# A decoder layer on eight cores: the first two key units are multiplied with the un-normalised input, and the layer norm is applied to their results

## The chip, the cores and the metric

The kernel runs on the 8 NeuronCores of one Trainium2 chip, as one program per core. A core has a matrix engine (PE, with a separate row for its weight loads, PEld), a vector engine (DVE), a scalar engine (ACT), a general engine (POOL) and a queue engine (SP) that here issues every DMA. SBUF is the on-chip memory; PSUM has eight banks into which PE accumulates. The metric is the device time of the slowest core, in microseconds (us). Most executions of a kernel agree within a few tenths of a per cent.

## The reference

One decoder layer for 512 tokens of width 1024, in float32. Cut to what the change touches:

```python
f1 = swiglu(modulate(x, sh1, sc1), ffn1_w_in, ffn1_w_out)
x  = layer_norm(ALPHA * x + 0.5 * g1 * f1, ln1_g, ln1_b)      # the first norm
h  = modulate(x, sh2, sc2) @ w_mix_in
qa, kv_lat, qi, ki, wi, qb, kv6, gb, gm = split(h)            # kv6 = kc, vc, ks, vs, kw, vw
ya = dsa_mixer(qa, kv_lat, qi, ki, wi, ...)                   # indexer logits, top-k mask, attention
yb = nsa_mixer(qb, kv6, gb, ...)                              # compressed, selected, window attention
mix = (gate_a * (ya @ w_br_a) + gate_b * (yb @ w_br_b)) @ w_mix_out
x  = layer_norm(ALPHA * x + g2 * mix, ln2_g, ln2_b)
x  = layer_norm(ALPHA * x + 0.5 * g3 * swiglu(modulate(x, sh3, sc3), ...), ln3_g, ln3_b)
```

## The kernel before, in words

Every core computes the first feed-forward network and all keys and values for all 512 tokens, and queries, attention and everything behind it for its own 64 tokens. Activations lie transposed: the 1024 features are 8 chunks of 128 partitions, the tokens are 512 columns. The weights come as a stream of 192 units of 128x1024 floats (512 KB). SP issues them in order into a ring of 12 raw buffers; more raw buffers (`MORE_RAW`, `MORE_AT`) join the ring later, when what lay in their place is no longer needed. The function `buffers` works out which earlier unit must be done before a unit may be loaded into its slot.

For the key, value and feed-forward units the product is made from split operands. ACT rounds a weight unit to its high part (`w_hi`, line 879 through `hi_until`), DVE or POOL subtracts it from the raw unit for the low part (`w_lo`, lines 1174 and 476), and PE adds hi*hi, hi*lo and lo*hi (lines 523 to 525): 24 matmuls of 512 columns for a unit of 8 chunks. There are three such pairs of parts (`NSPLIT`), so the parts of a unit can be made when the unit three places ahead of it in the stream is done; `ahead(u)` is the call that makes the parts of the unit that follows u in u's buffer. Each engine runs its own list in the order in which it is written. Nothing is planned at run time, and an engine whose next instruction waits does nothing else.

The stages around the change:

* The last eight output units of the first feed-forward network, `("out", 2, c)`, have 18 matmuls each. For each c, ACT makes the high part of a unit ahead, DVE makes its low part, adds the unit's PSUM bank into `xa` (line 1296), ACT squares the new chunk (line 969), and DVE adds the chunk and its square to two running sums (lines 1301, 1307). PE may start unit c only when chunk c-2 has been added, as two banks alternate.
* The first norm. PE sums over partitions with a matrix of ones (lines 602, 606), so that mean and mean square lie in all partitions. ACT and DVE make 1/std over 128x512 (lines 1313 to 1316), POOL subtracts the mean from the 8 chunks (line 454), DVE multiplies each by 1/std (line 1321), ACT applies scale and shift (line 915) and makes `u_hi`, DVE makes `u_lo` (line 1223).
* PE multiplies units `small` (index keys, index weights and branch gates) and `lat` (the latent keys and values) chunk by chunk as the input becomes ready (lines 617 to 619), then `ks`, two index query units (`qi`, line 535), `kc`, small transposes, two pairs of query units (line 546), `vc`, two more pairs, `kw`, and then the four indexer logits (line 659). A logits matmul beyond the second waits for ACT's relu of an earlier one (line 1031).
* ACT copies each key unit out of PSUM (`kv_copy`). This call first runs `ahead(u)`: for `vc` that is the high part of `vw`, which waits until the raw unit `vw` has landed. The rotation of keys and queries runs on DVE.

Behind this stage come the gate units, `vs`, `vw`, the compression network, attention, the branch products, and the second feed-forward network on the core's own tokens, whose 66 units are the tail of the stream. Ten raw buffers of the tail (`"inputs"`) join the ring when `vw` has been multiplied.

Of the kernel before, what the change touches and what calls it, by code (L numbers as in the profile page):

```python
# [21 lines left out]
F32 = mybir.dt.float32  # L22
F32R = mybir.dt.float32r
# [6 lines left out]
P = 128  # L30
# [38 lines left out]
def stream_units():  # L69
# [25 lines left out]
for _u, _n in enumerate(NAMES):  # L95
# [4 lines left out]
POOL_LO = [U[("kv", n)] for n in ("kc", "vc", "vs", "vw")]  # L100
# [8 lines left out]
    "xa": (U[("kv", "small")] + RAW + 4, 4),  # L109
# [8 lines left out]
    "inputs": (156, 160, 164, 168, 172, 176, 180, 184, 64, 68),  # L118
    "sources": (112, 116, 120, 124),
    "tmp": (72, 76, 80, 84),  # L120
    "merged": (96,),
# [44 lines left out]
def decoder_layer(nc, x_t, c_row, w_ada_t, vecs, consts, rope_tab, small_w, ln_rows, stream, out):  # L166
    ctx = ExitStack()
    with ctx:
# [18 lines left out]
        causal_b = sb("causal_b", [P, S], BF16)  # L187
        wi = sb("wi", [T, NI])
# [18 lines left out]
        def at(name, kb, shape, dt=F32):  # L207
# [17 lines left out]
        roped = [at(f"roped{i}", 88 + 2 * i, [P, S]) for i in range(2)]  # L225
        kc = at("kc", 92, [P, S])
        vc = at("vc", 94, [P, S])
        cmp_in = [at(f"cmp_in{t}", 96 + 4 * t, [P, CL2, 2, CW]) for t in range(2)]
        strip = [at(f"strip{i}", 104 + 2 * i, [P, W]) for i in range(2)]
        us = at("us", 108, [P, DC, T])  # L230
        acc = at("acc", 110, [T, S])
        ki2 = at("ki2", 112, [P, S])
        kvl = at("kvl", 114, [P, S])
        kvsq = at("kvsq", 116, [P, S])
        v_t = [at(f"v_t{i}", 118 + 2 * i, [P, S]) for i in range(2)]
# [6 lines left out]
        ys = [at(f"ys{m}", 88 + m, [P, HC, T]) for m in range(2)]  # L242
        hid = at("hid", 92, [P, CHID])
        hid_k = at("hid_k", 94, [P, 2, 2 * CW])
        hid_v = at("hid_v", 94.5, [P, 2, 4, CW])
        kcmp = at("kcmp", 95.5, [P, 2 * CW])
        gates = [at("gate_b", 96, [P, W]), at("gate_a", 104, [P, W])]
# [13 lines left out]
        rows = at("rows", 88, [P, 4, W])  # L261
        gate_rows = at("gate_rows", 100, [P, 2, W])
        z = at("z", 108, [P, W])
        zsq = at("zsq", 110, [P, W])
# [29 lines left out]
        ub_ready, uh_ready, u_ready, t_ready, centred = (sem(n) for n in ("ub_ready", "uh_ready", "u_ready", "t_ready", "centred"))  # L294
# [3 lines left out]
        stats_done, mean_ready, mean2_ready, var_ready, std_ready = (  # L298
            sem(n) for n in ("stats_done", "mean_ready", "mean2_ready", "var_ready", "std_ready"))
# [57 lines left out]
        KV_BANK = {"small": 0, "lat": 1, "ks": 6, "kc": 0, "vc": 1, "kw": 6, "vs": 3, "vw": 0}  # L357
# [12 lines left out]
        def _(sp):  # L370
            def load_unit(u):
                v = BEFORE[u]
                if u == MORE_RAW["hidden"][0]:

                    sp.wait_ge(units_done, U[("kv", "small")])
                    sp.dma_start(cs_tab[:, :, :], rope_tab).then_inc(rope_loaded, 16)
                if u == MORE_RAW["xa"][0]:

                    sp.wait_ge(t_ready, DC)
                    sp.wait_ge(ub_ready, 2 * DC)  # L380
                    sp.wait_ge(res_ready, 1)
# [18 lines left out]
                if v is not None:  # L400

                    if v in SPLIT:
                        wait_lo(sp, v)
                    else:
                        sp.wait_ge(units_done, v + 1)
# [32 lines left out]
        def _(pool):  # L438
# [13 lines left out]
            pool.wait_ge(mean_ready, 1)  # L452
            for k in range(DC):
                tt(xa[:, k, :], xa[:, k, :], tmp[2][:, :], ALU.subtract).then_inc(centred, 1)  # L454


            pool.wait_ge(units_done, U[("kv", "small")])
            for t in range(2):
                nc.gpsimd.memset(cmp_in[t][:, :, :, :], 0.0).then_inc(cmp_zeroed, 1)

            def residual(p, x):

                g, b = (aff[:, 4 * p + n, :].unsqueeze(2).to_broadcast([P, DC, T]) for n in (2, 3))
                tt(res[:, :, :], x, g, ALU.mult).then_inc(res_scaled, 1)
                pool.wait_ge(res_scaled, p + 1)
                tt(res[:, :, :], res[:, :, :], b, ALU.add).then_inc(res_ready, 1)

            pool.wait_ge(t_ready, DC)
            residual(0, xa[:, :, OWN])
            pool.wait_ge(u_ready, 2 * DC)  # L470
            tt(us[:, :, :], u_hi[:, :, OWN].bitcast(F32), u_lo[:, :, OWN].bitcast(F32), ALU.add).then_inc(us_ready, 1)
# [6 lines left out]
            for n in ("kc", "vc", "vs"):  # L478
                unit_lo(U[("kv", n)])
# [26 lines left out]
        def _(pe):  # L506
# [73 lines left out]
            for g, js in enumerate(GROUPS):  # L580
# [9 lines left out]
                for c in range(DC):  # L590
# [6 lines left out]
                    if g == 2 and c == DC - 1:  # L597
                        for n in range(2):

                            pe.wait_ge(*((added_done, DC - 1) if n else (sum_ready, 1)))  # L600
                            pe.wait_ge(consts_ready, 8)
                            mm(bank[6 + n][:, :], ones_d[:, :], tmp[4 + n][:, :], start=True, stop=False)
            for n in range(2):
                pe.wait_ge(*((sq_done, DC) if n else (z_done, 3 * DC)))
                of = tmp[6 + (DC - 1) % 2] if n else xa[:, DC - 1, :]
                mm(bank[6 + n][:, :], ones_d[:, :], of[:, :] if n else of, start=False, stop=True).then_inc(stats_done, 1)


            pair = [U[("kv", "small")], U[("kv", "lat")]]
            for u in pair:  # L610
                wait_lo(pe, u)
            for k in range(DC):
                pe.wait_ge(u_ready, DC + k + 1)
                for i, u in enumerate(pair):
                    hi, lo = parts(u)
                    w = slice(k * P, (k + 1) * P)
                    mm(bank[i][:, :], hi[:, w], u_hi[:, k, :], start=k == 0, stop=False)  # L617
                    mm(bank[i][:, :], hi[:, w], u_lo[:, k, :], start=False, stop=False)  # L618
                    last = mm(bank[i][:, :], lo[:, w], u_hi[:, k, :], start=False, stop=k == DC - 1)  # L619
                    if k == DC - 1:  # L620
                        last.then_inc(units_done, 1)

            def kv_unit(name):
                unit(U[("kv", name)], bank[KV_BANK[name]], u_hi, u_lo)

# [15 lines left out]
            pe.wait_ge(kv_evac, KV_NTH["lat"])  # L641
            mm(bank[3][:, :], ones_r[:, :], kvsq[:, :], start=True, stop=True).then_inc(ms_done, 1)
# [19 lines left out]
            pe.wait_ge(kv_std, 1)  # L662
# [981 lines left out]
```

## Time and profile before

| what | us |
|---|---|
| three runs, median (lowest to highest) | 623.89 (622.03 to 624.31) |
| the profiled execution, device time | 621.58 |
| its span on the slowest core (core 0) | 619.7 |
| spans of the eight cores | 612.9 to 619.7 |
| PE busy, core 0 | 571.3 (92%) |
| DVE busy, core 0 | 337.1 (54%) |
| ACT busy, core 0 | 204.2 (33%) |
| mean granted PE clock, core 0 | 0.976 |

All times below are in the profiled execution of core 0, counted from the start of its span. Busy time of PE is modelled from pipelined matmuls. A float32 matmul that isn't split shows as two records. "idle before" in brackets is the time that an engine waited ahead of an instruction, and what ended it.

### The profile page before, as it was taken

How to read it: one execution, taken by the hardware profiler on the slowest of the kernel's cores; microseconds unless marked ns; L12 is line 12 of the kernel's file. 1: busy time of each engine (PE TensorE's matmuls, PEld its weight loads, DVE VectorE, ACT ScalarE, POOL GpSimd, SP SyncE). 2: the span in 40 equal slices, each digit the busy share in tenths (PEclk: the TensorE clock that was granted, in tenths of full speed). 3: DMA queues.
4: the chain of work that ended last, by engine and by line, in shares of the span. 5: the costliest groups of instructions: out<-in, count | busy, mean ns of one | idle time of the engine just before them, and what ended most of it. 6: DMA issues, size and time to landing. Idle time of an engine off the chain costs nothing.

```text
span 619.7 us, 6914 instructions; the slowest of 8 cores (612.9 to 619.7 us)
## 1 busy us (share of the span) xinstructions
PE 571.3 (92%) x2667; PEld 400.7 (65%) x2667; DVE 337.1 (54%) x526; ACT 204.2 (33%) x314; POOL 42.8 (7%) x46
## 2 busy tenths in 40 slices
PE   2998999999999999999999999299989989799995
PEld 0876788888888888888888787186545445333421
DVE  2767555656565556656556477855689382310002
ACT  3344553211232322122232335476224465321200
POOL 0000000000000000000000000843720000000000
PEclk9999999999999999999999999689979999989998
DMA  7999944754665666566476222336849999999992
GB/s 198 345 291 328 330 158 170 260 179 173 237 238 183 246 231 204 189 238 237 159 250 236 102 103 102 136 89 222 315 133 284 336 344 319 330 297 331 345 313 92
DMA packets 40228, 143.67 MB, mean 232 GB/s; under 512 B 4610, under 2 KB 4866, under 8 KB 40068
## 3 DMA queue, kind: packets, MB, share of 16 engines
q1 hardware_dynamic: 40196, 143.23, 68.5%
q8 instruction: 21, 0.34, 0.2%
q14 instruction: 11, 0.09, 0.1%
HBM read 142.95 MB, written 0.26 MB: 231 GB/s over the span
## 4 chain that ended last, share of the span: by engine, by line
PE 79%; DVE 4%; DMA 3%; ACT 3%; issue 2%; DVEq 0%; SPq 0%; ACTq 0%
PE bank L523 18%; PE bank L525 18%; PE bank L524 18%; PE bank L546 14%; DMA raw<-stream 3%; PE bank L689 1%; PE bank L759 1%; PE bank L777 1%; PE bank L738 1%; PE bank L617 1%; DVE xa L1321 1%; PE bank L618 1%; PE bank L557 1%; PE bank L619 1%; ACT w_hi L879 1%
## 5 line engine op out<-in xcount | busy, mean ns | idle before, releaser
L1174 DVE TENSOR_TENSOR w_lo<-raw,w_hi 128x1024 fp32r<-128x1024 f32 x71 | 86.8, 1225 | 122.2 <-ACT w_hi L879 122.2
L879 ACT ACTIVATE w_hi<-raw 128x1024 fp32r<-128x1024 f32 x75 | 79.1, 1057 | 186.7 <-PE bank L525 173.4
L523 PE MATMUL bank<-u_hi,w_hi 128*128 128x512 f32 x336 | 131.4, 391 | 0.7 <-ACT tmp L935 0.7
L524 PE MATMUL bank<-u_lo,w_hi 128*128 128x512 f32 x336 | 130.8, 389 | 0.0
L525 PE MATMUL bank<-u_hi,w_lo 128*128 128x512 f32 x336 | 130.7, 389 | 0.0
L1197 DVE SCALAR_TENSOR_TENSOR ada<-ada,c_act 128x1024 f32<-128x1024 f32 x72 | 86.3, 1218 | 7.1 <-ACT c_act L926 6.9
L523 PEld LDWEIGHTS bank<-u_hi,w_hi 128*128 128x128 f32 x336 | 63.0, 188 | 17.8 <-issue 3.6
L525 PEld LDWEIGHTS bank<-u_hi,w_lo 128*128 128x128 f32 x336 | 63.1, 188 | 13.2
L524 PEld LDWEIGHTS bank<-u_lo,w_hi 128*128 128x128 f32 x336 | 63.1, 188 | 12.9
L523 PE MATMUL bank<-h_hi,w_hi 128*128 128x512 f32 x176 | 69.1, 393 | 1.2 <-DVE h_lo L1254 1.1
L525 PE MATMUL bank<-h_hi,w_lo 128*128 128x512 f32 x176 | 68.5, 389 | 0.0
L524 PE MATMUL bank<-h_lo,w_hi 128*128 128x512 f32 x176 | 68.5, 389 | 0.0
L523 PEld LDWEIGHTS bank<-h_hi,w_hi 128*128 128x128 f32 x176 | 33.0, 188 | 10.0 <-DVE h_lo L1254 2.4
L525 PEld LDWEIGHTS bank<-h_hi,w_lo 128*128 128x128 f32 x176 | 33.0, 188 | 7.0
L524 PEld LDWEIGHTS bank<-h_lo,w_hi 128*128 128x128 f32 x176 | 33.0, 188 | 6.8
L454 POOL TENSOR_TENSOR xa<-xa,tmp 128x512 f32<-128x512 f32 x8 | 11.4, 1459 | 317.0 <-ACT tmp L879 317.0
L546 PE MATMUL bank<-raw,us 128*64 128x512 f32 (+1 forms) x124 | 33.1, 584 | 0.0
L573 PE MATMUL bank<-u_hi,w_hi 128*128 128x512 f32 x64 | 18.3, 432 | 12.1 <-ACT w_hi L879 12.1
L879 ACT ACTIVATE h_hi<-tmp 128x512 fp32r<-128x512 f32 x22 | 13.9, 633 | 37.6 <-DVE tmp L1250 37.6
L577 PE MATMUL bank<-u_lo,w_hi 128*128 128x512 f32 x64 | 25.4, 397 | 0.0
L578 PE MATMUL bank<-u_hi,w_lo 128*128 128x512 f32 x64 | 25.3, 395 | 0.0
L573 PEld LDWEIGHTS bank<-u_hi,w_hi 128*128 128x128 f32 x64 | 12.6, 205 | 18.3 <-ACT w_hi L879 15.8
(261 smaller groups left out, 625.2 us busy)
## 6 DMA issues: line engine op xcount, KB each, us to landing
raw<-stream SPq DMA_DIRECT2D x127, 512.0 KB, 8.2
ada<-w_ada_t SPq DMA_DIRECT2D x72, 512.0 KB, 5.6
raw_inputs<-stream SPq DMA_DIRECT2D x20, 512.0 KB, 17.4
raw_xa<-stream SPq DMA_DIRECT2D x16, 512.0 KB, 13.4
raw_hidden<-stream SPq DMA_DIRECT2D x12, 512.0 KB, 13.1
raw_sources<-stream SPq DMA_DIRECT2D x8, 512.0 KB, 17.6
raw_tmp<-stream SPq DMA_DIRECT2D x8, 512.0 KB, 14.4
xa<-x_t SPq DMA_DIRECT2D x8, 256.0 KB, 9.4
```

What stands on the lines that cost most here:

```text
L454: tt(xa[:, k, :], xa[:, k, :], tmp[2][:, :], ALU.subtract).then_inc(centred, 1)
L523: mm(psum[:, :], hi[:, w], x_hi[:, k, :], start=k == 0, stop=False)
L524: mm(psum[:, :], hi[:, w], x_lo[:, k, :], start=False, stop=False)
L525: last = mm(psum[:, :], lo[:, w], x_hi[:, k, :], start=False, stop=k == count - 1)
L546: last = mm(psum[rows_of(half), :w], x[:, k, :], raw[SLOT[u]][:, j * w:(j + 1) * w], start=k == 0, stop=k == chunks - 1)
L557: last = nc.tensor.transpose(to[:, c * P:(c + 1) * P], src[:, c * P:(c + 1) * P], ident)
L573: mm(bank[j][:, :], hi[:, cols[j]], u_hi[:, k, :], start=k == 0, stop=False)
L577: mm(bank[j][:, :], hi[:, cols[j]], u_lo[:, k, :], start=False, stop=False)
L578: last = mm(bank[j][:, :], lo[:, cols[j]], u_hi[:, k, :], start=False, stop=k == DC - 1)
L879: return nc.scalar.activation(to, of, ACT.Copy, scale=scale)
L1174: tt(lo[:, :], raw[SLOT[u]][:, :], hi[:, :].bitcast(F32), ALU.subtract).then_inc(lo_ready, 1)
L1197: nc.vector.scalar_tensor_tensor(out=w, in0=w, scalar=1.0, in1=c_act[:, :], op0=ALU.mult, op1=ALU.mult, accum_out=mod[:, a:a + 1]).then_in ...
```

## The change

* The first norm's gain is folded into a plain input: while the last output units run, ACT multiplies each new chunk of `xa` by the modulation's scale column (into `tmp`), makes `u_hi`, and DVE makes `u_lo`. No mean and no 1/std are in it.
* `small` and `lat` are multiplied with this plain input. Their columns are corrected afterwards: two column vectors per unit (the weights times the scale and shift columns) are computed by 16 small float32 matmuls at c = 3, copied on DVE at c = 5, and `uncentre` on DVE and an Identity on ACT apply 1/std, mean and shift to the 128x512 results.
* The statistics are made in token columns: PE takes the running sums as weights against one column of ones (16 more small float32 matmuls), DVE and ACT compute on 128x4, and 1/std and mean/std are spread back over all partitions by two diagonal matrices (DVE) and two matmuls (`spread`).
* The normed input for the other key units goes to new buffers `k_hi`, `k_lo`: DVE multiplies by 1/std and subtracts (both from PSUM), POOL no longer takes part. `ks` and `kc` are multiplied side by side as its chunks become ready.
* The stream and the order on PE change: ks, kc, qi, vc, two query pairs, kw, two query pairs. ACT's copy of `vc` moves ahead of the rotation of the index queries. POOL makes the low parts of `vs` and `vw` only. Buffers move, and four raw buffers (`"xa"`) join the ring five units later.

```diff
-    names += [("kv", "ks")] + [("qi", i) for i in range(2)]
-    names += [("kv", "kc")] + [(n, i) for i in range(2) for n in ("qb", "qa")]
-    names += [("kv", "vc")] + [(n, i) for i in range(2, 4) for n in ("qb", "qa")]
-    names += [("kv", "kw")] + [("gm", 1, i, s) for i in range(2) for s in range(2)]
+    names += [("kv", "ks"), ("kv", "kc")] + [("qi", i) for i in range(2)]
+    names += [("kv", "vc")] + [(n, i) for i in range(2) for n in ("qb", "qa")]
+    names += [("kv", "kw")] + [(n, i) for i in range(2, 4) for n in ("qb", "qa")]
+    names += [("gm", 1, i, s) for i in range(2) for s in range(2)]
...
-POOL_LO = [U[("kv", n)] for n in ("kc", "vc", "vs", "vw")]
+POOL_LO = [U[("kv", n)] for n in ("vs", "vw")]
...
-    "xa": (U[("kv", "small")] + RAW + 4, 4),
+    "xa": (U[("kv", "small")] + RAW + 9, 4),
...
# PE, among the output units, then the statistics between the first chunks of small and lat
+                    if g == 2 and c == 3:
+                        for i, u in enumerate((U[("kv", "small")], U[("kv", "lat")])):
+                            wait_raw(pe, u)
+                            for k in range(DC):
+                                last = mm(bank[3][:, 2 * i:2 * i + 2], raw[SLOT[u]][:, k * P:(k + 1) * P], aff[:, 0:2, k], ...)
+            def token_sums(n, parts_of):
+                for t in range(KT):
+                    for i, of in enumerate(parts_of):
+                        last = mm(bank[6][:, n * KT + t:n * KT + t + 1], of[:, t * P:(t + 1) * P], ones_d[:, :1], ...)
+            for k in range(DC):
+                pe.wait_ge(u_ready, DC + k + 1)
+                for n in ("small", "lat"):
+                    key_chunk(U[("kv", n)], bank[KV_BANK[n]], u_hi, u_lo, k)
+                if k == 0:
+                    pe.wait_ge(sum_ready, 1)
+                    pe.wait_ge(z_done, 3 * DC)
+                    token_sums(0, (tmp[4][:, :], xa[:, DC - 1, :]))
+                    pe.wait_ge(added_done, DC - 1)
+                    pe.wait_ge(sq_done, DC)
+                    token_sums(1, (tmp[5][:, :], tmp[6 + (DC - 1) % 2][:, :])).then_inc(stats_done, 1)
+                if k in (3, 4):
+                    spread(k - 3)
+            for k in range(DC + 1):
+                if k < DC:
+                    pe.wait_ge(u_ready, 2 * DC + k + 1)
+                    key_chunk(U[("kv", "ks")], bank[KV_BANK["ks"]], k_hi, k_lo, k)
+                if k:
+                    key_chunk(U[("kv", "kc")], bank[KV_BANK["kc"]], k_hi, k_lo, k - 1)
...
-            kv_unit("ks")
             pe.wait_ge(us_ready, 1)
+            pe.wait_ge(spread_read, 2)
             for i in range(2):
                 own_unit(U[("qi", i)], bank[2], us, i, DC, NI * HD)
-            pe.wait_ge(kv_evac, KV_NTH["small"])
-            kv_unit("kc")
+            pe.wait_ge(kv_evac, KV_NTH["lat"])
+            kv_unit("vc")
...
             query_pair(0)
             query_pair(1)
-            kv_unit("vc")
+            pe.wait_ge(kv_evac, KV_NTH["ks"])
+            kv_unit("kw")
             query_pair(2)
             query_pair(3)
-            pe.wait_ge(kv_evac, KV_NTH["ks"])
-            kv_unit("kw")
             pe.wait_ge(q_roped, 1)
             for h in range(NI):
                 if h < 2:
-                    pe.wait_ge(kv_evac, KV_NTH[("kc", "vc")[h]])
+                    pe.wait_ge(*((kv_evac, KV_NTH["vc"]) if h else (kv_std, 1)))
                 else:
                     pe.wait_ge(relu_done, h - 1)
# ACT, per output unit, after the square
+                        if c >= 2:
+                            act.wait_ge(u_ready, DC + c - 1)
+                        copy(tmp[c % 2][:, :], xa[:, c, :], aff[:, 0, c:c + 1]).then_inc(ub_ready, 1)
+                        act.wait_ge(ub_ready, DC + c + 1)
+                        copy(u_hi[:, c, :], tmp[c % 2][:, :]).then_inc(uh_ready, 1)
...
+            ahead(U[("kv", "lat")])
+            act.wait_ge(uncentred, 1)
+            mark(nc.scalar.activation(tmp[4][:, :], tmp[5][:, :], ACT.Identity, scale=-1.0, bias=norm_cols[:, 0, 1:2]))
...
             kv_copy("kc")
+            kv_copy("vc")
             act.wait_ge(strip_turned, 1)
             swap(q_turn[:, :, :], turned_part(bank[4], 2), P).then_inc(q_swapped, 1)
...
-            nc.scalar.activation(kvsq[:, :], bank[3][:, :], ACT.Sqrt, bias=eps[:, :]).then_inc(kv_std, 1)
-            kv_copy("vc")
+            nc.scalar.activation(kvsq[:, :], bank[0][:, :], ACT.Sqrt, bias=eps[:, :]).then_inc(kv_std, 1)
             kv_copy("kw")
# DVE, per output unit, and after the chunks
+                        if c:
+                            plain_lo(c - 1)
...
+            for k in range(DC):
+                if k and k + 1 < DC:
+                    scale_chunk(k + 1)
+                dve.wait_ge(scaled, k + 1)
+                tt(xa[:, k, :], xa[:, k, :], bank[2][:, :], ALU.subtract).then_inc(t_ready, 1)
+                if k >= 2:
+                    input_lo(2, k - 2)
+                if k == 4:
+                    lo_until(U[("kv", "kc")])
+            for k in range(DC - 2, DC):
+                input_lo(2, k)
...
+            lo_until(U[("kv", "vc")])
+            dve.wait_ge(spread_read, 2)
+            uncentre(0, "small", tmp[4][:, :], tmp[5][:, :])
+            uncentre(1, "lat", kvsq[:, :], kvl[:, :])
```

`uncentre` waits for its unit, multiplies the PSUM bank by 1/std (one operand in SBUF) and then makes one scalar_tensor_tensor from two SBUF operands. `key_chunk` is three matmuls of 512 columns.

## Rows read from the trace of the kernel before

**Rows 1.** Page, section 2: busy tenths of PE in 40 slices of the span

```profile
PE   2998999999999999999999999299989989799995
```

**Rows 2.** Windows: start:end length, busy us of each engine, PE clock, DMA share, GB/s

```profile
388.90:400.80 11.90, 0.01 (x1) 0.00 (x0) 10.83 (x8) 5.33 (x8) 11.90 (x9) 0.64 0.37 149
400.80:406.00 5.20, 5.13 (x12) 4.11 (x13) 5.00 (x8) 3.37 (x6) 1.14 (x2) 0.50 0.01 3
448.40:451.10 2.70, 0.02 (x2) 0.00 (x0) 0.62 (x1) 2.64 (x6) 2.46 (x4) 0.86 0.58 238
451.10:457.10 6.00, 5.98 (x14) 1.71 (x16) 5.62 (x8) 1.63 (x3) 1.72 (x2) 0.50 0.00 0
...
480.00:605.00 125.00, 115.06 (x731) 49.96 (x729) 31.30 (x84) 38.95 (x86) 0.00 (x0) 0.99 1.00 327
```

**Rows 3.** Timeline, one output unit, ACT and DVE: start us, length us, engine

```profile
377.30 1.06 ACT L879 ACTIVATE w_hi<-raw 128x1024 fp32r<-128x1024 f32 x1 [0.36 <-PE bank L525]
...
378.46 1.23 DVE L1174 TENSOR_TENSOR w_lo<-raw,w_hi 128x1024 fp32r<-128x1024 f32 x1 [0.73 <-ACT w_hi L879]
379.61 0.74 DVE L1296 SCALAR_TENSOR_TENSOR xa<-bank,mod,xa 128x512 f32<-128x512 f32 x1
...
380.38 0.63 ACT L969 ACTIVATE tmp<-xa 128x512 f32<-128x512 f32 x1 [2.02 <-DVE xa L1296]
381.38 1.06 ACT L879 ACTIVATE w_hi<-raw 128x1024 fp32r<-128x1024 f32 x1 [0.36 <-PE bank L525]
```

**Rows 4.** Timeline, ACT in the first norm: scale and shift, then the high part

```profile
397.40 0.81 ACT L915 ACTIVATE tmp<-xa,aff 128x512 f32<-128x512 f32 x1 [0.86 <-DVE xa L1321]
398.12 0.61 ACT L879 ACTIVATE u_hi<-tmp 128x512 fp32r<-128x512 f32 x1
```

**Rows 5.** Timeline, PE: float32 matmuls with 512 columns, and with 64

```profile
385.21 1.98 PE L602 MATMUL bank<-tmp,ones_d 128*128 128x512 f32 x4
...
469.54 1.00 PE L673 MATMUL bank<-smw,kvl 128*128 128x64 f32 x8
```

**Rows 6.** Timeline, DVE: two steps of the norm, and a step on four columns

```profile
404.47 0.68 DVE L1321 TENSOR_TENSOR xa<-xa,tmp 128x512 f32<-128x512 f32 x1
405.08 0.69 DVE L1223 TENSOR_TENSOR u_lo<-tmp,u_hi 128x512 fp32r<-128x512 f32 x1
...
495.62 0.16 DVE L1425 TENSOR_TENSOR cmp_n<-cmp_n,gate_c 128x4 f32<-128x4 f32 x1
```

**Rows 7.** Timeline, POOL and DVE running at the same time, twice

```profile
388.76 11.40 POOL L454 TENSOR_TENSOR xa<-xa,tmp 128x512 f32<-128x512 f32 x8 [316.96 <-ACT tmp L879]
389.20 0.69 DVE L1313 TENSOR_TENSOR tmp<-bank,tmp 128x512 f32<-128x512 f32 x1 [2.60 <-ACT tmp L974]
...
443.15 2.39 POOL L476 TENSOR_TENSOR w_lo<-raw,w_hi 128x1024 fp32r<-128x1024 f32 x1 [2.89 <-ACT w_hi L879]
...
443.21 2.88 DVE L1352 TENSOR_TENSOR strip<-tmp,tmp 128x512 f32<-128x512 f32 x1
```

**Rows 8.** Timeline: the first two query pairs, the loads they free, ACT behind one

```profile
428.83 3.65 PE L546 MATMUL bank<-raw,us 128*64 128x512 f32 x16
...
430.79 3.39 SPq L406 DMA_DIRECT2D raw<-stream  x5
...
441.95 1.06 ACT L879 ACTIVATE w_hi<-raw 128x1024 fp32r<-128x1024 f32 x1 [8.61 <-DMA raw<-stream]
```

**Rows 9.** Timeline: index queries, copy of kw, last two logits, two gate pairs

```profile
431.46 1.11 ACT L879 ACTIVATE q_turn<-bank 32x128 f32<-32x128 f32 x4
...
434.49 0.78 DVE L1339 TENSOR_TENSOR q_i<-q_part,q_turn 128x128 f32<-128x128 f32 x1
...
447.45 3.00 ACT L879 ACTIVATE tmp<-bank 128x512 f32<-128x512 f32 x5 [3.96 <-PE bank L525]
...
451.12 2.44 PE L659 MATMUL bank<-ki,q_i 64*64 64x512 f32 x4 [2.70 <-ACT tmp L1031]
453.49 5.47 PE L546 MATMUL bank<-raw_xa,us 128*64 128x512 f32 x16
```

More of the change, by code:

```diff
@@ L356, in decoder_layer @@
         FIRST_ITEM = {p: 2 * p for p in range(len(PAIRS))}
-        KV_BANK = {"small": 0, "lat": 1, "ks": 6, "kc": 0, "vc": 1, "kw": 6, "vs": 3, "vw": 0}
+        KV_BANK = {"small": 0, "lat": 1, "ks": 6, "kc": 3, "vc": 1, "kw": 6, "vs": 3, "vw": 0}
         KV_NTH = {n: i + 1 for i, n in enumerate(KV_BANK)}
@@ L403, in load_unit @@
                         wait_lo(sp, v)
+                        if v in (U[("kv", "small")], U[("kv", "lat")]):
+                            sp.wait_ge(cols_done, 2)
                     else:
@@ L450, in _ @@
             nc.gpsimd.tensor_copy(causal_b[:, :], causal).then_inc(consts_ready, 1)
[L452 to L457, printed above, removed]
+            pool.wait_ge(u_ready, 3 * DC)
+            tt(us[:, :, :], k_hi[:, :, OWN].bitcast(F32), k_lo[:, :, OWN].bitcast(F32), ALU.add).then_inc(us_ready, 1)
+            g, b = (aff[:, n, :].unsqueeze(2).to_broadcast([P, DC, T]) for n in (2, 3))
+            tt(res[:, :, :], xa[:, :, OWN], g, ALU.mult).then_inc(res_scaled, 1)
+            pool.wait_ge(res_scaled, 1)
+            tt(res[:, :, :], res[:, :, :], b, ALU.add).then_inc(res_ready, 1)
+            pool.wait_ge(units_done, U[("kv", "lat")] + 1)
             for t in range(2):
                 nc.gpsimd.memset(cmp_in[t][:, :, :, :], 0.0).then_inc(cmp_zeroed, 1)
[L461 to L471, printed above, removed]
             def unit_lo(u):
@@ L596, in _ @@
                     unit(U[("out", g, c)], bank[4 + c % 2], h_hi, h_lo, len(js), js[0] if c == 0 else None)
[L597 to L606, printed above, removed]
@@ L609, in _ @@
-            pair = [U[("kv", "small")], U[("kv", "lat")]]
-            for u in pair:
-                wait_lo(pe, u)
+                    if g == 2 and c == 3:
+                        for i, u in enumerate((U[("kv", "small")], U[("kv", "lat")])):
+                            wait_raw(pe, u)
+                            for k in range(DC):
+                                last = mm(bank[3][:, 2 * i:2 * i + 2], raw[SLOT[u]][:, k * P:(k + 1) * P], aff[:, 0:2, k], start=k == 0, stop=k == DC - 1)
+                            last.then_inc(cols_done, 1)
@@ new lines, in token_sums, with spread @@
+            def token_sums(n, parts_of):
+                for t in range(KT):
+                    for i, of in enumerate(parts_of):
+                        last = mm(bank[6][:, n * KT + t:n * KT + t + 1], of[:, t * P:(t + 1) * P], ones_d[:, :1], start=i == 0, stop=i == 1)
+                return last
+            def spread(n):
+                pe.wait_ge(diag_ready, n + 1)
+                mm(bank[(7, 2)[n]][:, :], ones_d[:, :], tmp[2 + n][:, :], start=True, stop=True).then_inc(spread_done, 1)
@@ L612, in _ @@
+            pe.wait_ge(consts_ready, 8)
             for k in range(DC):
                 pe.wait_ge(u_ready, DC + k + 1)
[L614 to L621, printed above, removed]
+                for n in ("small", "lat"):
+                    key_chunk(U[("kv", n)], bank[KV_BANK[n]], u_hi, u_lo, k)
+                if k == 0:
+                    pe.wait_ge(sum_ready, 1)
[6 more added lines that the diff above has]
+                    spread(k - 3)
@@ new lines, in _ @@
+                    if g == 2 and c == 5:
+                        dve.wait_ge(cols_done, 2)
+                        nc.vector.tensor_copy(norm_cols[:, :, :], bank[3][:, :4].rearrange("p (u n) -> p u n", u=2))
+            plain_lo(DC - 2)
+            dve.wait_ge(stats_done, 1)
+            mean, sq, var, std, rstd = (ln_s[:, n, :] for n in (0, 1, 3, 4, 5))
+            step(nc.vector.tensor_copy(mean, bank[6][:, :KT]))
+            step(tt(sq, mean, mean, ALU.mult))
+            step(tt(var, bank[6][:, KT:2 * KT], sq, ALU.subtract))
```

165 lines of the change are left out of this document (97 added, 68 removed).

## Prediction

> **What bounds the kernel now.** I read the busy slices of the page first. PE is at 9 tenths nearly everywhere and falls to 2 in the 26th of 40 slices, the stretch of the first norm [rows 1]. The windows there say what it costs: 11.9 us without a matmul, then 5.2 us at a granted clock of 0.50, the lower of its two levels (1.2 of 2.4 GHz), before 1.00 returns, so 11.9 + 2.6 us in all [rows 2]. A second hole of 2.7 us, before the third indexer logit, is followed by 6.0 us at 0.50, some 3 us more [rows 2, 9]. From 480 us on the DMA engines are full (share 1.00, 327 GB/s) [rows 2]: the tail of the stream sets the end, and ten of its buffers open only when `vw` has been multiplied. So a change ahead of `vw` moves the end by as much as it moves `vw`, and I follow PE up to there. Before, PE leaves the output units at 385.2 [rows 5], starts the first query pair at 428.83 [rows 8], is through the logits at 453.49 and has two gate pairs in another 5.47, so `vs` starts at 458.9 [rows 9].
>
> **Prices.** An output unit of 18 matmuls takes 4.08 us (two starts of `w_hi`, each 0.36 us behind PE, lie 4.08 apart [rows 3]): 0.227 us a matmul, 5.44 for a whole key unit, 0.68 for one chunk of it. A float32 matmul with few columns is two records of at most 1.00 / 8 = 0.125 us, one with 512 columns two of about 0.45 [rows 5]. No row has 2 columns or 1. Bounds are 0.06 and 0.19 a record (half and one and a half times the row with 64 columns, as an estimate); I take 0.11, the row without its last drain.
>
> **1. The output units.** PE gets 16 matmuls, 32 x 0.11 = 3.6 us (2 to 6). ACT gets a scaled copy and a high part per chunk, DVE a low part. These close a ring: high part of the weights to low part 1.16, to the sum into `xa` 1.15, to the square 0.77 [rows 3], then square to copy 0.55, copy to high part 0.72, high part to the next weights' high part 0.55 from starts and lengths [rows 3, 4]. Sum 4.90, against 4.08 on PE. PE waits for the chunk two places back, which is 0.7 us early now; five turns of 0.82 less 0.7 make it 3.4 us late. The two don't add, since ACT and DVE catch up while PE does the small matmuls. I take 3.6: PE ends at 388.8. As the ring still runs, chunk 6 is added at 388.6 (six turns late), and behind its two sums and a low part chunk 7 is complete only at 392.2.
>
> **2. The statistics.** PE does chunk 0 of `small` and `lat` (1.36), stands still from 390.2 to 392.2, then 32 records, 3.6 us: 395.8. Four matmuls of 512 columns go, but half of their time lay ahead of chunk 7. The 128x4 steps cost 0.2 us each [rows 6] in place of whole tiles, yet they gain nothing: they are done by 398.5, while in PE's order the first spread stands behind chunks 1 to 3 (4.08) and the second behind chunk 4. With 0.9 us a spread the second is there at 403.0.
>
> **3. The normed chunks.** Three steps a chunk now stand on DVE (scale, subtract, low part; 0.61 us apart [rows 6]) where two did, and POOL's 11.4 us of subtraction go [rows 7]. Six steps and a wait for ACT give the first chunk at 407.3; PE has just finished `small` and `lat`, so that gap is really closed. Sixteen more steps (9.8), the parts of `kc` in between (1.8) and a wait for ACT at the end (0.7) give the last at 419.6. PE runs `ks` and `kc` beside it, but stands from 408 to 413 for the low part of `kc`, queued on DVE behind chunk 4. With half clock after that it has `kc` and `qi` done by about 426.5. Nothing hangs on this, as the next wait is later.
>
> **4. The hand-over to `vc`.** `vc` needs the bank of `lat`. ACT must copy the two spreads (1.2), then make the high part of `vc` (421.3), DVE its low part and four correction steps, ACT another 3.8 us (two corrections, two small copies, two half swaps, a square). Behind DVE's first correction wait ACT's whole list, and behind that PE. Without disturbance this ends at 428.0. But POOL now does `us` and the residual in the same 4 us. Where POOL and DVE read two SBUF operands at once, a step took 2.88 instead of 0.69 us; one with an operand in PSUM was not held [rows 7]. Two held steps cost 1.7: I take 429.7. PE has then idled about 3 us, and rows 2 say what follows such a hole: half clock, 2.6 to 3.0 us lost. `vc` ends at 429.7 + 5.44 + 2.6 = 437.7, the small products at 439.4, where the first query pair starts.
>
> **5. The query pairs and `vw`.** Before, two pairs (3.6), `vc`, two pairs and `kw` followed; now two pairs, `kw`, two pairs. PE is ready for the logits at 452.0 (before 447.3), so 4.7 us late. And here a wait that was harmless starts to count. ACT's copy of `vc` first makes the high part of `vw`, and stood 8.61 us for that unit's DMA [rows 8] with nothing urgent behind it. Now `vw` goes into the buffer of `qa` 1, which comes free at the end of the second pair (443.0), and behind ACT's copy of `vc` stand the turn of the index queries, the square root for the key norm and the copy of `kw`. All of them hold the logits. Before, `vw` was there 9.5 us after the end of the second pair (432.4 to 441.95), as the last of the five units that the two pairs let go; 512 KB at 327 GB/s are 1.6 us. Now it is the fourth of five. If units are served in order it lands after 7.9 us, if they share, after 9.5; I take 7.9. The Trainium skill (DMA: Bandwidth & Descriptors, "Two DMAs through the same engine are not ordered") says that descriptors of one queue on one engine start in order but are pipelined; by that the fifth unit costs `vw` little, and no row here tells it apart.
>
> So ACT wakes at 450.9: high part 1.06, `vc` 0.6, turn 1.11 (453.7), three DVE steps of up to 0.78 [rows 9]: first logit at 455.5, PE idle for 3.5 us. ACT meanwhile needs 0.9 us for two small steps and 3.0 for `kw` [rows 9], then a relu: third logit at 458.1, the fourth ends at 459.9, against 453.49: 6.4 late. The gate pairs, slowed before, mostly have their clock back by then (4.1 instead of 5.47): `vs` starts at 464.0, 5.1 late.
>
> **The sum.** +5.1 us, +3.6 from the output units, the rest from the exchange of one long hole for four short ones. Nothing behind `vs` changes in kind. Against the profiled execution (span 619.7, device time 621.58) that is 626.7; the runs' median is 2.3 us above that execution, so 623.9 + 5.1 = 629.0.
>
> **Rivals.** A: `vw` is not late. If it lands within about 4.3 us of the second pair, the four units of PE's work (9.05 us) cover ACT and DVE. Logits end at 454.3, gates at 457.9: 1.0 us early, and 3.6 early if the clock holds in `vc` too: 622.9 down to 620.3. For it: DMA is idle ahead of the pairs. Against: the 9.5 us of rows 8. This is the case in which the kernel is not slower. B: the front is hidden, `vw` still late. If PE's small matmuls and ACT's copies fit into ACT's 2 us of idle time a unit [rows 3], the chain starts 3.6 us earlier; with the late `vw` some 1.4 us remain: 625.3. Against: the ring is a chain, and idle time in it is no room. C: both are hidden, so that the removed hole shows: about 6 us faster, 618. D: worse. The clock also falls at the 2 us hole in the statistics, or DVE's top-k, which begins later than before by more than PE does, becomes late for the attention: 2 to 4 us more, 631 to 633. The change does what it says in all of them: the hole at 389 to 401 closes.
>
> **How the numbers follow.** Forecast 0.55 (own range 625.5 to 631.5), A 0.15, B 0.09, C 0.08, D 0.13. A measurement of this kernel tells about 0.5%, 3.1 us, from no change. Slower by more: most of the forecast (0.47) and D, 0.60. Within: the rest of the forecast, B and most of A, 0.27. Faster: C and the end of A, 0.13. The range reaches from A's far end to D's: 620.5 to 633.
>
> **What would show it.** Step 1: output units about 0.8 us longer, or a block of narrow matmuls of 3 to 4 us at c = 3. Step 2: two short holes on PE at the column sums, DVE idle before it scales. Step 4: `vc` starting after ACT's square of `lat`, POOL beside the corrections, clock 0.50 behind it. Step 5: ACT's `w_hi` of `vw` with a wait on DMA of 10 us or more, and the turn, root and `kw` copies right behind it; PE idle before the first logit. It is wrong if ACT gets `vw` without a wait, if the output units keep 4.08 us, or if the DMA engines are not full behind `vw`.

## The result, and the profile after

The changed kernel takes 633.96 us (median), the kernel before 623.03 beside it: a ratio of 1.017, 95% interval 1.014 to 1.020. One of its four runs took 687.3 us with a mean clock of 0.83 to 0.88 on four cores, and some experiments below ran where all cores' mean clock was near 0.91 and the kernel before took 645 to 649 us, so ratios are taken among undisturbed runs of one chip only (here 631.94 to 635.06). It is slower, as forecast, but by 10.9 us and not by 5.1, and it lies 1 us above the range. The profiled execution took 632.86 us, span 630.9 on core 7.

Where the time went is read off TensorE's timeline, in three stretches that meet: the output units from the moment the last hidden chunk is there; from their end to the first query pair; from there to the start of `vs`. All are us, "8 cores" is a median with its ends; the forecast column is worked out from the times in the prediction.

| stretch | before, core 0 | before, 8 cores | forecast | after, 8 cores |
|---|---|---|---|---|
| output units | 29.4 | 29.4 | 33.0 | 34.9 (33.3 to 36.5) |
| their end to first query pair | 43.6 | 43.4 (42.8 to 43.9) | 50.6 | 49.0 (49.0 to 50.7) |
| first query pair to `vs` | 30.1 | 29.6 (27.4 to 30.2) | 24.6 | 27.7 (27.2 to 29.5) |
| `vs` to the end | 160.8 | 160.8 | as before | 161.1 |

The fourth line says that nothing behind `vs` adds to the time: `vs` starts 9.9 us later in the median over the cores, the span ends 10.1 later. In the median the first and third are longer than forecast by 1.9 and 3.1 us, the second shorter by 1.6. On core 7, whose span sets the time, the three are 34.9, 50.7 and 29.5: longer by 1.9, 0.1 and 4.9, and the first begins 0.9 us earlier than on core 0 before. Together that is the 6.0 us by which `vs` (470.0 for 464.0) misses the forecast there.

The page of after (core 7), busy slices and clock, as in [rows 1] for before:

```profile
PE   4978999999999999999999998979789979799994
PEclk9999999999999999999999989779969999989999
DMA  8999934856677567657783236214949999999993
```

The 2 of before in the 26th slice is gone, as meant. In its place stand several slices of 7 and 8 in PE and in its clock, and the DMA row stays low for longer (2, 1, 4 in the 26th to 28th slice, where the page of before has 3, 3, 6).

TensorE's timeline of after, core 7 (start, length, and in brackets the idle time ahead):

```profile
368.16 3.63 PE L598 MATMUL bank<-aff,raw 128*128 128x2 f32 x32
...
393.27 0.38 PE L605 MATMUL bank<-ones_d,tmp 128*128 128x1 f32 x2 [1.95 <-DVE xa L1331]
...
418.57 0.79 PE L618 MATMUL bank<-k_hi,w_hi 128*128 128x512 f32 x1 [2.57 <-DVE w_lo L1203]
...
433.29 0.50 PE L520 MATMUL bank<-k_hi,w_hi 128*128 128x512 f32 x1 [0.42 <-ACT kvsq L1027]
...
440.50 3.65 PE L543 MATMUL bank<-raw,us 128*64 128x512 f32 x16
...
459.32 1.97 PE L680 MATMUL bank<-ki,q_i 64*64 64x512 f32 x4 [5.89 <-DVE q_i L1412]
461.98 2.44 PE L680 MATMUL bank<-ki,q_i 64*64 64x512 f32 x4 [0.70 <-ACT tmp L1060]
464.36 5.72 PE L543 MATMUL bank<-raw,us 128*64 128x512 f32 x16
```

The hole of 11.96 us (11.9 in [rows 2]) has become five: 1.95, 0.83 (at 415.02, not shown), 2.57, 0.42 and 5.89; the hole before the third logit has shrunk from 2.70 to 0.70. What they cost in clock is in the windows of the same core (length, busy time of PE, PEld, DVE, ACT, POOL, granted clock, DMA share, GB/s):

```profile
368.10:371.70 3.60, 3.60 (x34) 3.56 (x33) 2.75 (x5) 2.83 (x4) 0.00 (x0) 1.00 0.46 146
373.00:376.40 3.40, 3.40 (x10) 2.62 (x9) 2.59 (x4) 1.88 (x3) 0.00 (x0) 0.50 0.47 154
393.30:399.90 6.60, 6.60 (x32) 6.60 (x33) 0.42 (x1) 3.21 (x6) 0.00 (x0) 0.51 0.47 142
399.90:403.80 3.90, 3.90 (x10) 3.11 (x11) 3.58 (x10) 0.21 (x1) 0.00 (x0) 0.51 0.00 0
418.60:424.00 5.40, 5.40 (x13) 4.23 (x14) 4.80 (x8) 3.80 (x6) 0.00 (x0) 0.50 0.29 97
459.30:464.40 5.10, 4.39 (x10) 0.90 (x10) 5.07 (x4) 3.05 (x6) 4.63 (x7) 0.50 0.26 104
```

Four times the clock falls to 0.50, and the first time without any idle time ahead of it: TensorE is busy for all of 368.1 to 371.7, with narrow matmuls, and 1.3 us later the clock is down for 3.4 us. The second fall lasts 10.2 us on this core and 6.8 on the other seven, and so the second stretch is 50.7 us here and 49.0 there.

The last hole has its cause on ScalarE. Its timeline in after, core 7:

```profile
440.43 2.98 ACT L900 ACTIVATE tmp<-bank 128x512 f32<-128x512 f32 x5
454.85 1.06 ACT L900 ACTIVATE w_hi<-raw 128x1024 fp32r<-128x1024 f32 x1 [11.43 <-issue]
455.93 0.60 ACT L900 ACTIVATE vc<-bank 128x512 f32<-128x512 f32 x1
456.55 1.11 ACT L900 ACTIVATE q_turn<-bank 32x128 f32<-32x128 f32 x4
...
458.33 2.98 ACT L900 ACTIVATE tmp<-bank 128x512 f32<-128x512 f32 x5
```

The wait of 8.61 us that had nothing urgent behind it [rows 8] is now 11.43, and `vc`, the turn of the index queries, the root and the copy of `kw` stand in a row behind it. The trace names "issue" where before it named the DMA; what else that instruction waits for, the end of `vc`, was there at 438.9. The second pair, whose end frees the buffer, ended at 444.05, and ScalarE got `vw` 10.8 us later and not 7.9 (9.5 to 10.8 on the eight cores; before, 8.7 to 10.1). Why, the queue of SP and the DMA engines show (core 7 of after, then windows of after and of before, same core):

```profile
432.05 1.19 SPq L413 DMA_DIRECT2D raw<-stream  x2
433.35 2.56 SPq L413 DMA_DIRECT2D raw_xa<-stream  x4
...
435.96 0.47 SPq L413 DMA_DIRECT2D raw<-stream  x1
...
444.18 1.64 SPq L413 DMA_DIRECT2D raw<-stream  x3
```

```profile
410.00:420.00 10.00, 6.59 (x24) 4.49 (x23) 9.26 (x15) 7.18 (x11) 0.00 (x0) 0.87 0.06 13
420.00:430.00 10.00, 10.00 (x37) 8.06 (x36) 8.05 (x13) 6.71 (x11) 4.41 (x3) 0.79 0.11 41
430.00:440.00 10.00, 9.58 (x53) 7.02 (x51) 6.39 (x9) 7.84 (x15) 2.02 (x3) 1.00 0.61 161
440.00:450.00 10.00, 10.00 (x44) 5.69 (x44) 1.99 (x3) 3.36 (x6) 6.42 (x7) 1.00 1.02 307
```

```profile
410.00:420.00 10.00, 10.00 (x50) 7.90 (x50) 5.28 (x4) 5.84 (x10) 7.32 (x4) 1.00 0.67 176
420.00:430.00 10.00, 10.00 (x52) 6.53 (x48) 4.12 (x6) 6.83 (x12) 2.20 (x1) 1.00 0.82 298
```

Before, the stream ran on from 411 us. After, the buffers that it needs next open late (those of the low parts of `ks` and `kc`, of the two index query units, and the four of the `xa` group), so the engines are nearly idle until 430; then seven units are issued between 432 and 436, and `vw` comes behind them while the share is 1.02. The trace also has each load's landing (core 7: the loads issued at 432.05, at 435.96 and, for `vw`, at 444.55; the last number is us from issue to landing):

```profile
raw<-stream SPq DMA_DIRECT2D x1, 512.0 KB, 5.2
...
raw<-stream SPq DMA_DIRECT2D x1, 512.0 KB, 12.6
...
raw<-stream SPq DMA_DIRECT2D x1, 512.0 KB, 10.2
```

So `vw` landed at 454.8, just ahead of ScalarE's start at 454.85: the wait shown as "issue" is one for this load. The loads issued from 432 to 446 land in the order of issue, 1.2 to 3.0 us apart. When the second pair ended, three of the seven were still in flight, and with the three units that the pairs had freed ahead of `vw`, seven landings, its own included, took 10.7 us.

### The profile page after: what moved, and what is told of

The parts are those of the page before. It is cut to its first block, busy times and chain, and to the rows that moved or that the text cites. A ratio compares the mean times of both kernels' runs of the same rounds, so it can differ in the third digit from the quotient of the medians.

```text
span 630.9 us, 7073 instructions; the slowest of 8 cores (625.5 to 630.9 us)
## 1 busy us (share of the span) xinstructions
PE 585.5 (93%) x2727; PEld 412.9 (65%) x2727; DVE 340.3 (54%) x554; ACT 213.7 (34%) x330; POOL 25.1 (4%) x36
## 4 chain that ended last, share of the span: by engine, by line
PE 75%; DMA 7%; DVE 7%; ACT 6%; issue 3%; SPq 0%; DVEq 0%; ACTq 0%
PE bank L520 17%; PE bank L522 17%; PE bank L521 17%; PE bank L543 14%; DMA raw<-stream 5%; ACT w_hi L900 2%; DMA xa<-x_t 2%; DVE ada L1226 2%; PE bank L710 1%; PE bank L605 1%; PE bank L780 1%; PE bank L798 1%; PE bank L759 1%; PE bank L554 1%; PE bank L680 1%
## 5 line engine op out<-in xcount | busy, mean ns | idle before, releaser
L1203 DVE TENSOR_TENSOR w_lo<-raw,w_hi 128x1024 fp32r<-128x1024 f32 x74 | 90.6, 1227 | 127.4 <-ACT w_hi L900 127.3
L520 PE MATMUL bank<-u_hi,w_hi 128*128 128x512 f32 x288 | 112.1, 389 | 0.7 <-ACT tmp L961 0.7
L521 PE MATMUL bank<-u_lo,w_hi 128*128 128x512 f32 x288 | 112.0, 389 | 0.0
L522 PE MATMUL bank<-u_hi,w_lo 128*128 128x512 f32 x288 | 112.0, 389 | 0.0
L520 PEld LDWEIGHTS bank<-u_hi,w_hi 128*128 128x128 f32 x288 | 54.1, 188 | 12.5 <-ACT tmp L961 1.2
L522 PEld LDWEIGHTS bank<-u_hi,w_lo 128*128 128x128 f32 x288 | 54.1, 188 | 11.2
L521 PEld LDWEIGHTS bank<-u_lo,w_hi 128*128 128x128 f32 x288 | 54.1, 188 | 11.1
L543 PE MATMUL bank<-raw,us 128*64 128x512 f32 (+1 forms) x116 | 33.3, 622 | 0.0
L570 PE MATMUL bank<-u_hi,w_hi 128*128 128x512 f32 x64 | 18.3, 432 | 10.9 <-ACT w_hi L900 10.9
L900 ACT ACTIVATE h_hi<-tmp 128x512 fp32r<-128x512 f32 x22 | 14.0, 635 | 38.2 <-DVE tmp L1285 38.2
L574 PE MATMUL bank<-u_lo,w_hi 128*128 128x512 f32 x64 | 25.5, 399 | 0.0
L575 PE MATMUL bank<-u_hi,w_lo 128*128 128x512 f32 x64 | 25.4, 397 | 0.0
L570 PEld LDWEIGHTS bank<-u_hi,w_hi 128*128 128x128 f32 x64 | 12.6, 205 | 17.1 <-ACT w_hi L900 14.6
L543 PEld LDWEIGHTS bank<-raw,us 128*64 128x64 f32 x116 | 9.9, 145 | 16.9 <-issue 16.8
## 6 DMA issues: line engine op xcount, KB each, us to landing
raw_xa<-stream SPq DMA_DIRECT2D x16, 512.0 KB, 12.3
```

Of the source, the lines that this page charges most:

```text
L520: mm(psum[:, :], hi[:, w], x_hi[:, k, :], start=k == 0, stop=False)
L521: mm(psum[:, :], hi[:, w], x_lo[:, k, :], start=False, stop=False)
L522: last = mm(psum[:, :], lo[:, w], x_hi[:, k, :], start=False, stop=k == count - 1)
L543: last = mm(psum[rows_of(half), :w], x[:, k, :], raw[SLOT[u]][:, j * w:(j + 1) * w], start=k == 0, stop=k == chunks - 1)
L570: mm(bank[j][:, :], hi[:, cols[j]], u_hi[:, k, :], start=k == 0, stop=False)
L574: mm(bank[j][:, :], hi[:, cols[j]], u_lo[:, k, :], start=False, stop=False)
```

## The experiments

The stretches of the changed kernel that are compared with are those of the table above; where the mean clock was near 0.91, this is said.

**ScalarE's wait for `vw`.** The high part of `vw` moves behind the relus:

```
 def kv_copy(name):
-    ahead(u)
+    if name not in ("vc", "kw"):
+        ahead(u)
...
     ... ACT.Relu ...
+hi_until(U[("kv", "vw")])
 kv_copy("vs")
```

> ScalarE makes the high part of vw behind the fourth relu; the copies of vc and kw no longer wait for that unit's DMA. Theory (the wait sets the logits): the holes before the first and third logit (4.6 to 5.9 and 0.7 us in the eight cores) nearly go, gates start about 6 us earlier, and the time falls by 5 to 8 us, to 626 to 629. Rival (the end is set by the stream of DMAs or by VectorE's top-k, not by the logits): the holes go but the time falls by less than 2 us, 632 or more.

This ran at a clock near 0.91 and beside no run of the changed kernel: 647.25 us, the kernel before 648.61, which decides nothing. The same edit was run again beside the changed kernel:

> The changed kernel itself, beside the others: 1.0 to 2.0% over the kernel before (1.017 when first measured), holes of 4.6 to 5.9 us before the first logit.

> ScalarE makes the high part of vw behind the fourth relu. Theory (ScalarE's wait for vw holds the logits): 5 to 8 us less than the changed kernel of this call, so within 0.7% of the kernel before or a little slower; from the first query pair to the first logit 14 us instead of 18, the four logits in 3.4 us instead of 5.0. Rival (the end is set by the DMA stream or VectorE's top-k): under 2 us less.

Measured: the changed kernel 632.9 and 635.3 us; with the edit 624.6 and 626.1; the kernel before 623.6 to 626.5. By the means (two runs of either kernel) the edit gives back 8.7 us, a little over the theory's 5 to 8, and its ratio to before is 1.001 (0.998 to 1.005). The changed kernel alone is as expected in time, 1.015 by the means, but its holes before the first logit are 4.3 to 7.2 us, wider than I had written. TensorE with the edit, core 0:

```profile
438.70 3.65 PE L543 MATMUL bank<-raw,us 128*64 128x512 f32 x16
...
451.56 1.08 PE L680 MATMUL bank<-ki,q_i 64*64 64x512 f32 x4
453.31 1.55 PE L680 MATMUL bank<-ki,q_i 64*64 64x512 f32 x4 [0.67 <-ACT tmp L1061]
454.79 3.65 PE L543 MATMUL bank<-raw,us 128*64 128x512 f32 x16
```

From the first query pair to the first logit it is 12.9 us, and the logits take 3.3. No idle time stands ahead of the first logit, the gates run at full clock (3.65 for 5.72), and the stretch from the first query pair to `vs` is 19.7 us on all eight cores, for 27.7. The wait is worth 8.0 us of it. The rival (the end is set elsewhere) is out.

**The place of `vw` in the stream.** ScalarE's order stays; `vw` is loaded and multiplied ahead of two gate pairs (the ten buffers `"inputs"` still join behind it):

```
-... (1, 2), (1, 3), (0, 0), (0, 1) ...; ("kv", "vw"); w1
+... (1, 2), (1, 3) ...; ("kv", "vw"); gm (0, 0), (0, 1); w1
```

> vw stands four units earlier in the stream, ahead of the two gate pairs (0,0) and (0,1), and TensorE multiplies it ahead of them; ScalarE's order is that of the changed kernel. Theory (vw lands late because of the units queued ahead of it, when nine buffers open at about 433 us): it lands 4 x 1.6 = 6.4 us earlier, ScalarE's wait of about 11 us shrinks to 3 to 5, the hole before the first logit to under 1.5 us, and the time falls by 4 to 7 us, to 627 to 630. Rival (units in flight share the engines, so that its place in the queue does not matter): it lands less than 2 us earlier and the time is 632 or more.

Ratio 1.004 (1.000 to 1.008), at a clock near 0.91 and with no changed kernel beside it, so the trace has to decide. ScalarE, core 2:

```profile
445.06 2.98 ACT L900 ACTIVATE tmp<-bank 128x512 f32<-128x512 f32 x5
452.84 1.06 ACT L900 ACTIVATE w_hi<-raw 128x1024 fp32r<-128x1024 f32 x1 [4.81 <-issue]
```

The wait is 4.8 us for 11.4 (2.5 to 5.5 on the eight cores, for 11.1 to 12.5), the hole before the first logit 0.30 on this core and gone on six others, and the stretch from the first pair to `vs` 20.8 to 22.3 us. In its new place the unit also takes another buffer, that of `vc`, and so is issued ahead of the query pairs, as the last of the seven (at 440.91, landed at 452.8). So an earlier place in the queue does bring `vw` earlier, and two different edits take away the same loss: the wait is the cause, and what lies ahead of `vw` in the queue sets its size.

**The narrow matmuls: left out, and alone.** First they are left out of the changed kernel:

> The 16 narrow matmuls at the fourth output unit are left out (the columns are filled with other data, so the index keys and the latent are wrong). Theory (they cost 3.5 us of TensorE and a further 1.8 because the granted clock falls behind them, and the ring of ScalarE and VectorE costs almost nothing): the output units end 5.0 to 5.5 us earlier, the clock stays at 1.00 to their end, and the time falls by 4.5 to 6 us, to 628 to 629.5. Rival (the ring of 4.82 us a chunk then sets the pace instead): output units end only 2 us earlier, time 631.5 to 632.5.

> The 16 narrow matmuls are left out (the columns are filled with other data, so the index keys and the latent are wrong). Theory (3.5 us on TensorE and 1.8 us of half clock behind them, no ring): 4.5 to 6 us less than the changed kernel of this call. Rival (the ring then sets the pace): under 2.5 us less.

The first run was at a clock near 0.91 (1.004, 1.000 to 1.008), with no changed kernel beside it; the second gave 628.0 and 633.1 us beside 632.9 and 635.3 of the changed kernel, too few to tell (1.010 of before, 0.993 to 1.028). The trace tells: the output units take 32.5 us on all eight cores, at full clock to their end in the second run, so 2.4 go and not 5. My theory (no ring) falls and the rival holds; the ring is there, as TensorE's starts show (core 0):

```profile
367.58 0.50 PE L518 MATMUL bank<-h_hi,w_hi 128*128 128x512 f32 x1 [0.44 <-DVE xa L1323]
372.39 0.50 PE L518 MATMUL bank<-h_hi,w_hi 128*128 128x512 f32 x1 [0.44 <-DVE xa L1323]
377.21 0.50 PE L518 MATMUL bank<-h_hi,w_hi 128*128 128x512 f32 x1 [0.40 <-DVE xa L1323]
```

A start every 4.81 us, with a wait for `xa` each time. Ring alone 32.5, both 33.3 (clock held) to 36.5. Next, the kernel before with nothing but the narrow matmuls added:

```
+if g == 2 and c == 3:
+    for i, u in enumerate((small, lat)): 8 x mm(bank[3][:, 2*i:2*i+2], raw[...], aff[:, 0:2, k])
```

> The kernel before, with only the 16 narrow matmuls added at the fourth output unit; nothing uses their results. Theory (they cost 3.5 us of their own, and the granted clock falls behind them for about 3 us, another 1.8, and the chain behind the output units moves as a whole): output units 5.0 to 5.5 us longer, time 4.5 to 5.5 us over the kernel before. Rival one (the clock falls in the changed kernel for another reason): 3.5 us. Rival two (the hole of 12 us takes it in): under 1 us.

Ratio 1.0085 (1.006 to 1.011), so 5.5 us of 645, as the theory said. The clock behind the block differs by core (the window 384 to 385 us on core 3, then on core 2):

```profile
384.00:385.00 1.00, 1.00 (x6) 1.00 (x6) 0.92 (x3) 0.63 (x1) 0.00 (x0) 0.54 0.42 66
...
384.00:385.00 1.00, 1.00 (x6) 0.82 (x5) 0.00 (x0) 0.00 (x0) 0.00 (x0) 1.00 0.08 29
```

On core 3 it falls to 0.54 right behind the block, and to 0.50 in the next two windows of 1 us; on core 2 it is 1.00 in all windows up to 390. It falls behind the block on seven of the eight cores. The slowest core sets the time, so the kernel pays for the fall.

**The ring alone broken.** ScalarE's plain copy and high part of chunk c move behind the next high part of the weights:

```
 ahead(U[("out", g, c)])
+if c: plain(c - 1)
 ... ACT.Square ...
-plain copy and high part of chunk c
```

> The changed kernel with only that later plain copy; the narrow matmuls stay at the fourth output unit. Theory (ring and narrow matmuls do not add; TensorE's own 5.3 us set the end): output units take 34.5 to 35 us, as in the changed kernel, and the time is the changed kernel's, 1.4 to 1.9% over the kernel before. Rival (they add in part): output units 1.5 to 3 us shorter and the time 2 to 3 us below the changed kernel.

Ratio 1.015 (1.008 to 1.022), like the changed kernel's 1.017, and output units of 33.9 to 38.2 us, on no core shorter than the changed kernel's 33.3. With the narrow matmuls in place no gain from breaking the ring shows; as this ran near 0.91 and beside no changed kernel, a gain of 1 or 2 us isn't ruled out.

**The spreads earlier.** `if k in (3, 4)` becomes `if k in (1, 2)`:

> The two spreads stand behind chunks 1 and 2 of the first two key units, not behind 3 and 4. Theory (the chain spread, scale, subtract, low part, corrections leads to vc): the first normed chunk is 2.5 to 3.5 us earlier, vc starts 2.5 to 3 us earlier, time down by 2 to 3.5 us, to 630.5 to 632. Rival (the wait for the low part of kc and TensorE's own work set vc): vc starts less than 1 us earlier, time 633 to 634.

Ratio 1.011 (1.001 to 1.021), at a clock near 0.91 and beside no changed kernel, so the time is open. TensorE, core 0, and a window there:

```profile
447.44 0.66 PE L520 MATMUL bank<-k_hi,w_hi 128*128 128x512 f32 x1 [2.68 <-ACT kvsq L1027]
448.75 0.63 PE L520 MATMUL bank<-k_hi,w_hi 128*128 128x512 f32 x1
```

```profile
447.40:451.20 3.80, 3.76 (x10) 2.98 (x11) 2.33 (x3) 3.75 (x6) 0.00 (x0) 0.55 0.77 277
```

`vc` starts 39.0 us behind the output units in the median of the cores (39.7 on core 0), in after 41.8 (43.5 on core 7): 2.8 earlier, as the theory said. From the first normed chunk's subtraction to `vc` it is 24.1 us in both (423.36 to 447.44; after, core 7, 409.18 to 433.29), one rigid chain of VectorE and ScalarE. But TensorE is now done before it, stands for 2.7 us on every core, and the clock falls behind that hole: the first query pair comes 47.8 us behind the output units in the median, for 49.0. The other 1.6 us are given back.

**All together.** The narrow matmuls behind chunk 0 of the first two key units (where TensorE stood), the spreads as above, `vw`'s high part behind the relus, VectorE's copy of the column vectors behind them, and `vc` waiting for the last read of its bank:

```
-pe.wait_ge(kv_evac, KV_NTH["lat"])
+pe.wait_ge(uncentred, 2)
 kv_unit("vc")
```

> All the mended terms at once: the narrow matmuls behind chunk 0 of the first two key units, where TensorE stood still, the spreads behind chunks 1 and 2, vc waiting for VectorE's last read of the bank of lat and not for ScalarE's square, the high part of vw behind the fourth relu. Theory (the terms add, as each is on the way to the logits): output units end 5.4 us earlier, vc starts about 10 us earlier than in the changed kernel, and with the 6 us at the logits the time is 13 to 16 us below it, so faster than the kernel before by 0.3 to 0.8%. Rival (what one of them gives, the clock or the next wait takes back): 6 to 9 us below it, still slower than the kernel before.

Eight runs of 619.6 to 625.1 us, ratio 0.997 (0.994 to 1.000): 11.6 us under the changed kernel by the means, between theory and rival. The logits give their 8.0 us, but the output units end 2.4 us earlier and not 5.4, and `vc` 4.5 earlier and not 10 (from the last hidden chunk). `vs` starts at 454.1 (median of the cores), 2.7 earlier than before the change. The ring now sets the output units (32.5 us on all cores), and the clock falls behind the narrow matmuls here too:

```profile
389.00 3.63 PE L627 MATMUL bank<-aff,raw 128*128 128x2 f32 x32
...
395.49 3.55 PE L599 MATMUL bank<-ones_d,tmp 128*128 128x1 f32 x16
```

The last 16 records of the sums, 1.8 us at 0.11 each, take 3.4 to the next start. With the ring broken as well:

> The combined kernel, and ScalarE makes the plain copy and high part of a chunk one output unit later, so that the next high part of the weights no longer stands behind them. Theory (in the combined kernel the ring of 4.82 us a chunk sets the output units, since the narrow matmuls are gone from there): output units take 29.4 to 29.7 us from the first unit's last chunk on, as before the change, instead of 32.5, and the time is 2.5 to 3.5 us below the combined kernel, 0.7 to 0.9% below the kernel before. Rival (the wait for chunk 7 and the clock behind the hole take it back): the output units end 3 us earlier but vc starts less than 1 us earlier, and the time is that of the combined kernel.

> The combined kernel with the later plain copy, once more. Theory (each mended term lies on the way to the logits): output units 29.4 us where the clock holds, vs 5 to 6 us earlier than in the kernel before, time 0.6 to 1.1% below it. Rival (the wait for chunk 7 and the clock take the output units' gain back): 0.2 to 0.5% below, as the combined kernel.

Ratio 0.994 (0.991 to 0.998) at a clock near 0.91, 0.6% and so a little under the theory's 0.7 to 0.9; in the second run 0.990 (0.979 to 1.000, two runs), with the output units at 29.4 us on all eight cores. `vs` starts at 453.4, only 0.7 earlier than without the ring broken (1.5 from the last hidden chunk) and 3.4 earlier than before the change, not 5 to 6. The second stretch now takes 48.1 to 49.8 us where it mostly took 48.1, so the rival, that the gain is taken back, holds for about half of it. This kernel is faster than the one before, by 0.2 to 0.9% in the first comparison.

## Why the prediction was right in its direction and wrong in its size

- **Step 1, output units: the clock was missed.** A narrow record costs 3.49 / 32 = 0.109 us, as taken; the ring turns in 4.82 us for 4.90 worked out; and the two don't add, as said. But behind the block of narrow matmuls the granted clock falls, and the sum has no term for it. It shows in the output units' lengths: 33.3 us where the clock held, 34.9 or 36.5 where it fell, on 13 of 16 cores in two profiles of the changed kernel. The median is 1.9 us over the forecast.
- **Step 2, statistics: the clock was left to a rival.** The hole is 1.95 us (forecast 2.0). The sums were to take 3.6 us; they took 4.0 to 5.1 on seven cores and 6.8 on core 7, where the clock is at 0.51 for all of them and for 3.9 us more. The second spread ends 17.7 us behind the output units on seven cores and 19.3 on core 7, not 14.2. This is the first half of rival D; its second half, a late top-k, does not show, as the stretch behind `vs` kept its length. Whether the hole or the narrow sums bring the clock down here no run separates; in the combined kernel it falls with no hole ahead of the sums.
- **Step 3, normed chunks.** From the first to the last it takes 12.3 us, as worked out; all of it lies later, from step 2. The wait for the low part of `kc` is there, 2.57 us and not 5, and nothing hangs on it, as said.
- **Step 4, hand-over: too dear.** From the last chunk to `vc` it is 7.9 us, not 10.1: VectorE's corrections took 0.68 and 0.81 us beside POOL's adds, so none was held as in [rows 7]. As the hole before `vc` is 0.3 to 1.6 us instead of 3, the clock stays up there: from `vc` to the first query pair it is 7.2 us, not 9.7. Errors cancelled: step 2 came out 3.5 us too long in the median, the rest of the stretch 5.0 too short, so that the second stretch misses by only 1.6. That it comes close is luck.
- **Step 5, query pairs: right wait, wrong size.** ScalarE's wait (forecast 10 us or more, measured 11.4), what stands behind it and the hole before the first logit are as told. `vw` comes 10.8 us behind the second pair on core 7, not 7.9, since I counted only the units that the pairs free and not the seven issued just before; the hole is 4.6 to 5.9 us, not 3.5, and the clock falls once more for logits and gates. The wait costs 8.0 us where the forecast had 464.0 - 457.9 = 6.1. The other 1.2 us of the third stretch are the path without the wait: 19.7 us where the forecast had 457.9 - 439.4 = 18.5. The Trainium skill (DMA: Bandwidth & Descriptors, "Two DMAs through the same engine are not ordered") has descriptors of one queue on one engine start in order. The loads of the trace land in that order too (432 to 446 us, above), which agrees with that.
- **The tail** moved as a whole, as said.

So the steps that failed are the clock in steps 1 and 2, which the sum put at nothing, and the size of the wait for `vw` in step 5; the mechanism of the wait was right. Rival A (`vw` not late) is what one edit of ScalarE's order makes of this change, but it comes out level with the kernel before (1.001), not 1.0 to 3.6 us faster. What stays open is why the fall of the clock differs by core: the same kernel shows cores with and without it behind the first narrow block in one execution, and core 7 has it 3.4 us longer in the statistics than the others.

## What to carry to other kernels

In an engine that works in order, a wait is harmless only as long as nothing urgent stands behind it; whoever moves a step past it should list that again, and count for a load what is already in flight, not only what the same event frees. Where a hole is filled by moving work, the clock belongs in the sum: here the narrow matmuls and several small holes took back all that the long hole had cost. Work taken off a path shows only down to the next ring or chain, so each was worth measuring alone.

## What the runs showed of the hardware that was not expected

The granted clock fell to 0.50 behind a stretch in which TensorE was busy all the time (3.60 of 3.60 us) with matmuls of 2 columns, and was at 0.51 all through a block of matmuls with 1 column (6.6 us, core 7). Added alone to the kernel before, the first block had this fall behind it on seven of eight cores. A matmul of 2 columns took about as long per record (0.109 us) as one of 64 (at most 0.125 [rows 5]).

Loads of 512 KB issued in a burst landed in the order of issue, 1.2 to 3.0 us apart; the seventh of them took 12.6 us from issue to landing, the first 5.2.
